# An SSM scan in chunks of 16 positions with u and z carried through DRAM, in a hybrid decoder layer on eight cores

## The chip, the cores and the metric

The kernel runs on the 8 NeuronCores of one Trainium2 chip. Every core works on its own share of the batch (one prompt sequence of 2048 positions and 16 sampling sequences of 8) with the same weights, and the cores don't speak to each other. The metric is the device time of one launch in microseconds, taken on the slowest core.

## The reference

One layer of a hybrid trunk, D = 1024. After a norm, one projection gives four groups of 512 channels, B, C, xc and u. B, C and xc feed a gated causal convolution of 3 taps; u feeds a state-space model (SSM) with 32 groups of 16 channels and 64 complex states each, a GELU z and a gate computed from all of z. Both halves go through one output projection; a SwiGLU of width 2816 and a final norm follow.

```
proj = rms_norm(x) @ w_in                       # [B | C | xc | u], 512 channels each
conv = B * causal_conv3(C * xc)
h_t  = lam_bar * h_{t-1} + B_bar u_t            # per group: 64 complex states, 16 inputs
y_t  = Re(C_ssm h_t) + D * u_t
z    = gelu(y);  ssm = z * sigmoid(z @ w_glu + b_glu)
x    = x + concat(conv, ssm) @ w_out
x    = x + (silu(hn @ w_gate) * (hn @ w_up)) @ w_down,   hn = rms_norm(x)
y    = rms_norm(x)
```

The last states of convolution and scan are outputs too.

## The kernel before, in words

A core's 2176 positions (2048 of the prompt, 128 of sampling) lie in the order (position within a chunk of 8, chunk): column s * 272 + c holds place s of chunk c, with 256 prompt chunks and 16 sampling sequences, each of which is one chunk. So "all chunks at place s" is one stretch of 272 columns.

The stages on TensorE (function tensor, L255) are:

1. Front. Norm, transposition of x (tr, L259) and the projection of u (proj, L281) in five column chunks of 436, from 17 tiles of x as they arrive. ScalarE copies u into UB[j] (j is a block of 128 channels, 8 SSM groups). Meanwhile VectorE builds the tables of the SSM: PB and TB (input tables of the chunk), CLR and CLI (output tables, keys "clr0" to "cli", the last of them the signal that others wait for).
2. Middle. For each block j: cx (L294) projects xc and C in five chunks, VectorE multiplies them (vx, L829); e_prompt (L303) computes what each chunk adds to the state at its end, from UB and the table BLT, 64 matmuls in tiles of 32 rows; VectorE turns, scans over 256 chunks and turns back (scan_part, L861, in two halves hk), which gives the state Z at the start of each chunk; bm (L298) projects B and mix (L841) multiplies it with the convolution; y_out (L365) computes y at each of 8 places: s + 1 matmuls of KT (the response within the chunk, a block of 128 channels with mostly zeros in it) and 8 matmuls of CH on Z. ScalarE applies the GELU (gelu, L593) and writes straight into MIX[4 + j]. b_table (L335) transposes the input tables through TensorE, k_table (L350) makes KT from CLR and CLI in float32. e_sample (L319) does the end states of the sampling sequences.
3. glu (L387), w_out (L399) with the second norm and transposition, gate_up (L410) and down (L425). In the last two TensorE works alone at the front of everything.

The order of work is written out by hand, one list for each engine. PSUM has 8 banks: Banks.turn (L68) makes whoever takes a bank wait for the reader of its last holder. In the middle the rings are: 4 banks (four) for projections and outputs, 4 for the end states. VectorE's list is at its end (first_half, L911, and the loop that calls it), ScalarE's before it (xc, L554; tap, L571, which scales the convolution input into CA before VectorE's taps, L850, add to it). GpSimd's list (L1116) holds the weight loads, which cast from float32, and some table copies: a wait of it holds up every later load. SyncE's list (L1226) holds the loads of x and the stores.

## Time and profile before

| what | value |
|---|---|
| runs, device time | 808.40, 809.97, 853.06 us; median 809.97 |
| profiled execution, span of the slowest core | 806.1 us (all cores 800.7 to 806.1) |
| granted TensorE clock, mean of a core | 0.988 to 0.989 on all eight |
| TensorE busy | 752.6 us, 93% of the span |
| VectorE busy | 373.4 us, 46% |
| ScalarE busy | 256.2 us, 32% |
| GpSimd busy | 63.0 us, 8% |
| DMA | 72.51 MB in 24397 packets, mean 90 GB/s |

A row of the profile gives the line of the kernel (L421), the engine (PE is TensorE's matmul, PEld its weight load, DVE VectorE, ACT ScalarE, POOL GpSimd, SPq the DMA queue of SyncE), the operation, the tile written and the tiles read, the shape and the count. Busy times of one engine can overlap for matmuls, as they are pipelined: the distance between starts tells the throughput. The span is the first to the last instruction of the core. The profiled execution has a span of 806.1 us, the median of the runs is 809.97 us: 3.9 us lie outside the span or between executions. The stages seen from TensorE: the front lasts to 82 us, the middle to 231.5 us, glu and w_out to 312 us, gate_up to 637 us, down to the end.

### The profile page before, as it was taken

Reading aid. Unit: us, or ns where it says so; the run is one execution under the profiler, and the core shown is the slowest. Engines: PE = TensorE matmul, PEld = TensorE weight load, DVE = VectorE, ACT = ScalarE, POOL = GpSimd, SP = SyncE. Lnnn points to the kernel's source line nnn. Section 1 sums busy time; section 2 is a strip of 40 time slices with the busy share of each in tenths; the row PEclk is TensorE's granted clock in tenths of the full one; section 3 lists DMA queues with packets and bytes.
Section 4 is the critical chain, followed back from the end, with each engine's and each line's share of the span. In section 5 each row is a group of like instructions: output and inputs, shape, how many; then the busy total and the mean of one; then the engine's idle time right before and its main releaser. Section 6 shows DMA issues by size and latency. Waiting matters only on the chain.

```text
span 806.1 us, 13070 instructions; the slowest of 8 cores (800.7 to 806.1 us)
## 1 busy us (share of the span) xinstructions
PE 752.6 (93%) x4853; PEld 393.5 (49%) x4876; DVE 373.4 (46%) x543; ACT 256.2 (32%) x488; POOL 63.0 (8%) x97
## 2 busy tenths in 40 slices
PE   1678899999799999999999999999999999999996
PEld 0345555555354555555555555555555444444442
DVE  3779899999935887112222212222221122323332
ACT  6686473454145555111111111111111121111111
POOL 3004060002000001010100100101000000000000
PEclk9998999999799999999999999999999999999999
DMA  8930204115345886242242332422420233333221
GB/s 209 309 83 7 48 4 65 17 24 83 78 106 225 277 244 165 49 76 43 41 78 39 55 64 40 71 48 40 79 40 1 105 105 104 105 105 105 104 99 60
DMA packets 24397, 72.51 MB, mean 90 GB/s; under 512 B 2832, under 2 KB 3856, under 8 KB 24336
## 3 DMA queue, kind: packets, MB, share of 16 engines
q0 software_dynamic: 10368, 24.12, 18.1%
q1 hardware_dynamic: 13680, 47.34, 17.5%
q8 instruction: 41, 0.67, 0.3%
q10 hardware_dynamic: 288, 0.21, 0.1%
q14 instruction: 20, 0.16, 0.1%
HBM read 77.60 MB, written 18.17 MB: 119 GB/s over the span
## 4 chain that ended last, share of the span: by engine, by line
PE 88%; DVE 4%; issue 3%; DMA 2%; ACT 2%; SPq 1%; DVEq 0%; ACTq 0%
PE PSUM L421 40%; PE PSUM L435 20%; PE PSUM L290 13%; PE PSUM L406 7%; DMA XR<-x 2%; PE PSUM L377 2%; PE PSUM L395 2%; PE PSUM L270 1%; PE PSUM L382 1%; PE PSUM L312 1%; DVE S L888 1%; ACT XT L506 1%; ACT JNK L489 1%; PE PSUM L345 1%; DVE XN L801 0%
## 5 line engine op out<-in xcount | busy, mean ns | idle before, releaser
L421 PE MATMUL PSUM<-XT,WGU 128*128 128x436 bf16 (+1 forms) x1760 | 324.0, 347 | 0.0
L421 PEld LDWEIGHTS PSUM<-XT,WGU 128*128 128x128 bf16 x1760 | 171.9, 98 | 151.0
L936 DVE TENSOR_TENSOR ACT<-PSUM,SIL 128x436 bf16<-128x436 f32 (+1 forms) x110 | 67.2, 611 | 252.5 <-PE PSUM L421 252.0
L435 PE MATMUL PSUM<-WD,ACT 128*128 128x512 bf16 x733 | 160.7, 379 | 2.0 <-DVE ACT L936 1.2
L740 ACT ACTIVATE SIL<-PSUM 128x436 f32<-128x436 f32 (+1 forms) x110 | 58.7, 534 | 258.8 <-PE PSUM L421 258.8
L290 PE MATMUL PSUM<-XT,WIN 128*128 128x436 bf16 (+1 forms) x640 | 125.0, 356 | 4.8 <-DVE XT L815 2.7
L435 PEld LDWEIGHTS PSUM<-WD,ACT 128*128 128x128 bf16 x748 | 73.1, 98 | 89.4 <-issue 1.4
L290 PEld LDWEIGHTS PSUM<-XT,WIN 128*128 128x128 bf16 x640 | 62.8, 100 | 62.8 <-issue 12.8
L1108 DVE TENSOR_TENSOR X1R<-PSUM,X1R 128x512 f32<-128x512 f32 x34 | 23.5, 691 | 84.5 <-PE PSUM L435 84.5
L489 ACT ACTIVATE JNK<-X1R 128x1024 bf16<-128x1024 f32 x17 | 18.0, 1057 | 138.4 <-DVE X1R L1108 138.4
L406 PE MATMUL PSUM<-WOUT,MIX 128*128 128x512 bf16 x264 | 60.4, 379 | 0.4
L270 PE MATMUL PSUM<-IDB,XN 128*128 128x128 bf16 x272 | 22.0, 234 | 29.9 <-DVE XN L801 28.3
L406 PEld LDWEIGHTS PSUM<-WOUT,MIX 128*128 128x128 bf16 x272 | 26.1, 98 | 29.0
L1127 POOL DMA_DIRECT2D WGU<-wgu x22 | 11.7, 530 | 358.4 <-PE PSUM L421 255.8
L270 PEld LDWEIGHTS PSUM<-IDB,XN 128*128 128x128 bf16 x272 | 18.8, 105 | 35.5 <-issue 31.3
L1086 DVE TENSOR_TENSOR X<-PSUM,X 128x512 f32<-128x512 f32 x34 | 23.3, 687 | 12.1 <-PE PSUM L406 12.1
L489 ACT ACTIVATE XN<-X 128x1024 bf16<-128x1024 f32 x17 | 18.0, 1057 | 33.0 <-DVE X L1086 33.0
L377 PE MATMUL PSUM<-UB,KT 128*128 128x272 bf16 x144 | 23.9, 296 | 3.8 <-DVE ZPO L907 3.3
L791 DVE RECIPROCAL RS<-RS 128x1 f32<-128x1 f32 (+1 forms) x43 | 6.8, 159 | 37.4 <-ACT RS L494 37.4
L506 ACT CAST XT<-PSUM 128x512 bf16<-128x512 f32 x43 | 23.0, 588 | 1.9 <-PE PSUM L270 1.8
L1113 DVE SCALAR_TENSOR_TENSOR YO<-X1R,RS,G3B 128x1024 f32<-128x1024 f32 x17 | 21.8, 1284 | 2.7 <-DVE RS L791 2.4
L807 DVE SCALAR_TENSOR_TENSOR XN<-X,RS,G2B 128x1024 bf16<-128x1024 f32 x17 | 21.8, 1284 | 2.1 <-DVE RS L791 0.5
(132 smaller groups left out, 522.3 us busy)
## 6 DMA issues: line engine op xcount, KB each, us to landing
WGU<-wgu POOLq DMA_DIRECT2D x22, 512.0 KB, 5.1
XR<-x SPq DMA_DIRECT2D x17, 512.0 KB, 17.0
X<-x SPq DMA_DIRECT2D x17, 512.0 KB, 5.9
x_s<-X SPq DMA_DIRECT2D x17, 512.0 KB, 3.5
X1R<-x_s SPq DMA_DIRECT2D x17, 512.0 KB, 4.1
y<-YO SPq DMA_DIRECT2D x17, 512.0 KB, 2.9
WD<-wd POOLq DMA_DIRECT2D x22, 256.0 KB, 5.9
WIN<-win POOLq DMA_DIRECT2D x16, 256.0 KB, 4.5
```

The source lines that it names most:

```text
L270: mm = e.matmul(PSUM[:, b, kk * 128:(kk + 1) * 128], lhsT=XN[i][:, k * 128:(k + 1) * 128], rhs=IDB[:, :], start=True, stop=True)
L290: mm = e.matmul(PSUM[:, b, 0:hi - lo], lhsT=WIN[i][:, k, :], rhs=XT[:, k, lo:hi], start=(k == 0), stop=(k == 7))
L377: e.matmul(PSUM[:, b, 0:NC_], lhsT=KT[:, j, tau, :], rhs=UB[j][:, (s - tau) * NC_:(s - tau + 1) * NC_], start=(tau == 0), stop=False, skip ...
L406: mm = e.matmul(PSUM[:, b, :], lhsT=MIX[k][:, t * 128:(t + 1) * 128], rhs=WOUT[k][:, half * 512:(half + 1) * 512], start=(k == 0), stop=(k ...
L421: mm = e.matmul(PSUM[:, b, 0:hi - lo], lhsT=WGU[f % 3][:, gi, k, :], rhs=XT[:, k, lo:hi], start=(k == 0), stop=(k == 7))
L435: mm = e.matmul(PSUM[:, b, :], lhsT=ACT_[f][:, t * 128:(t + 1) * 128], rhs=WD[f][:, half * 512:(half + 1) * 512], start=(f == 0), stop=(f ...
L489: e.activation(out=junk, in_=x, func=AF.Square, accum_out=SS[ci][:, t:t + 1]).then_inc(SQ.sem, SQ.up((ci, t)))
L506: e.copy(out=XT[:, hh * 4:hh * 4 + 4, t * 128:(t + 1) * 128], in_=PSUM[:, b, :].rearrange("p (k c) -> p k c", k=4)).then_inc(XTA.sem, XTA. ...
L740: e.activation(out=SIL[n % 2][:, 0:hi - lo], in_=PSUM[:, b, 0:hi - lo], func=AF.Silu).then_inc(SLA.sem, SLA.up((f, q)))
L936: e.tensor_tensor(out=ACT_[f][:, lo:hi], in0=PSUM[:, b, 0:hi - lo], in1=SIL[(5 * f + q) % 2][:, 0:hi - lo], op=MUL).then_inc(ACV.sem, ACV. ...
L1086: e.tensor_tensor(out=xs, in0=PSUM[:, b, :], in1=xs, op=ADD).then_inc(X1V.sem, X1V.up((t, half)))
L1108: e.tensor_tensor(out=xs, in0=PSUM[:, b, :], in1=xs, op=ADD).then_inc(Y1V.sem, Y1V.up((t, half)))
```

## The change

The chunk of the SSM has 16 places, made of two halves of 8, "first" and "second". The columns are ordered as place within the half (8), then first halves of the 128 prompt chunks, the 16 sampling sequences, second halves of the 128 prompt chunks (272 in all). The convolution is as before but for its halo.

- u goes to DRAM (u_s) from UB and comes back as UG[j], where the 128 rows are (channel of the group, place within the half) of one group, and each of the 8 groups has 272 columns: a group's place-and-channel product is then one full-height matmul. z is written in place of UG, goes to DRAM (z_s) and comes back into MIX[4 + j]. store_u, load_u, store_z and load_z stand in SyncE's list; load_z is 8 DMAs of 16 partitions for each j.
- y_out(j, k) does two groups: one Toeplitz matmul of 272 columns and one of 128 (first half on second half) for each, from the table TT, and 8 matmuls of 64 rows with CHT on Z. TT comes from KW through DRAM (k_s), eight DMAs.
- ends(j) replaces e_prompt: 32 full-height matmuls. ends_sample has 64.
- The scan runs over 128 chunks, so Z, the turning tables COS and SIN and S1 to S3 have half the columns, and scan_part has no halves.
- The tables have "near" and "far" parts (multiplied by the 8th power of lambda). Far parts come from lam8 (8 products on GpSimd), far_half (32 small operations on VectorE), far_c (24 products on GpSimd). CHP("last") is signalled after the last of far_c; tap(0) on ScalarE, mix(0, 0) on VectorE and load_z(0) wait for it. k_table makes three banks in place of one.
- GpSimd also takes B8 (six products), the copies into BD, the sampling part of u, the last states and the first six products of the sampling states (zn).
- The ring of TensorE in the middle has 6 banks, ends has 2. glu waits for load_z of all j, and load_z(2) waits for mix(2, 4).

```diff
+NCP = 128
+NSB = 16
+NH1 = NCP + NSB
...
+    u_s = nc.dram_tensor("u_s", [4, 128, NPOS], BF16, kind="Internal").ap()
+    z_s = nc.dram_tensor("z_s", [4, 128, NPOS], BF16, kind="Internal").ap()
+    k_s = nc.dram_tensor("k_s", [512, 384], BF16, kind="Internal").ap()
...
+        ugs = [u_s[j].rearrange("(g h) (s c) -> g (h s) c", g=8, s=8).rearrange("g p c -> p g c") for j in range(4)]
+        zst = lambda j: z_s[j].rearrange("p (g c) -> p g c", g=8)
+        zld = lambda j, g: z_s[j].rearrange("(s h) (g c) -> g h s c", h=16, g=8)[g]
...
+            def b_table(h, ri, ring):
+                e.wait_ge(*(PP(("tb", ri)) if h else TEV(ri)))
+                for g in range(4):
...
+            def k_table():
+                e.wait_ge(*PP("bd"))
+                e.wait_ge(*PV("cli"))
...
+                        for lt, rt, last in ((BD[o], rr, 0), (BD[o + 1], rc, 1)):
+                            mm = e.matmul(out, lhsT=lt[:, a, :], rhs=rt, start=(last == 0), stop=(last == 1),
+                                          tile_position=(0, 32 * k), skip_group_check=True)
...
+            def ends(j):
+                if j == 0:
+                    e.wait_ge(*MKA((0, 1, 3)))
+                e.wait_ge(*LDU[j](0))
...
+                    for k in range(4):
+                        for h, lo in ((1, NH1), (0, 0)):
+                            for g in range(2):
+                                ps = slice(64 * g, 64 * g + 64)
+                                mm = e.matmul(PSUM[ps, 6 + ri, k * NCP:(k + 1) * NCP], lhsT=BLT[:, h, ri, 4 * j + k, ps],
+                                              rhs=UG[j][:, 2 * k + g, lo:lo + NCP], start=(h == 1), stop=(h == 0),
+                                              tile_position=(0, 64 * g), skip_group_check=True)
...
+            def y_out(j, k):
+                z = ZR[j % 2]
+                if k == 0:
+                    e.wait_ge(*LV(("z1", j)))
+                    e.wait_ge(*ZHA(("h", j)))
+                    if j < 2:
+                        e.wait_ge(*ZHA(("c", j)))
+                    if j == 0:
+                        e.wait_ge(*LDT(7))
...
+                    ga = 8 * j + gl
+                    e.matmul(PSUM[:, b, 0:NC_], lhsT=TT[:, ga, 0:128], rhs=UG[j][:, gl, :], start=True, stop=False, skip_group_check=True)
+                    e.matmul(PSUM[:, b, NH1:NC_], lhsT=TT[:, ga, 128:256], rhs=UG[j][:, gl, 0:NCP], start=False, stop=False, skip_group_check=True)
+                for h, lo, n in ((0, 0, NH1), (1, NH1, NCP)):
...
+                        for g, b in enumerate(bb):
+                            ps = slice(64 * g, 64 * g + 64)
+                            mm = e.matmul(PSUM[:, b, lo:lo + n], lhsT=CHT[ps, h, ri, 4 * j + k, :],
+                                          rhs=z[ps, ri, k, 0:n], start=False, stop=(h == 1 and ri == 1),
+                                          tile_position=(64 * g, 0), skip_group_check=True)
...
+            cx(0, 1)
+            b_table(0, 0, six)
             k_table()
-            for q in range(1, 5):
-                cx(0, q)
-                if q < 4:
-                    b_table(q, four)
-            for i in range(4):
-                if i:
-                    bm(i - 1)
-                    y_out(i - 1, four)
-                if i < 3:
-                    for q in range(4):
-                        cx(i + 1, q)
-                    e_prompt(i + 1)
-                    cx(i + 1, 4)
-            e_sample()
-            y_out(3, four)
-            bm(3)
+            cx(0, 2)
+            b_table(0, 1, six)
+            cx(0, 3)
+            cx(0, 4)
+            ends(0)
+            for q in range(5):
+                cx(1, q)
+            ends(1)
+            for q in range(5):
+                cx(2, q)
+            bm(0, 0)
+            ends(2)
+            bm(0, 1)
+            y_out(0, 0)
+            bm(0, 2)
+            y_out(0, 1)
+            bm(0, 3)
+            y_out(0, 2)
+            bm(0, 4)
+            y_out(0, 3)
+            for q in range(5):
+                cx(3, q)
+                if q:
+                    y_out(1, q - 1)
+            ends(3)
+            for q in range(5):
+                bm(1, q)
+                if q:
+                    y_out(2, q - 1)
+            ends_sample(six)
+            for k in range(4):
+                y_out(3, k)
+            for j in range(2, 4):
+                for q in range(5):
+                    bm(j, q)
...
+            xc(1, 0)
+            e.wait_ge(*LDCC(0))
+            halo(0)
+            xc(1, 1)
+            xc(1, 2)
+            xc(1, 3)
+            xc(1, 4)
+            angles(2)
+            tap(0)
+            xc(2, 0)
+            halo(1)
...
+            angles(3)
+            sines(2)
+            sines(3)
+            for k in range(4):
+                gelu(0, k)
+            tap(1)
+            z_h0(2)
+            xc(3, 0)
+            halo(2)
+            for q in range(1, 5):
+                xc(3, q)
+                gelu(1, q - 1)
+            z_h0(3)
+            halo(3)
...
+            def far_half(ri):
+                x, t, op = ((PB[0], PB[1], SUB), (PB[2], PB[3], ADD))[ri]
+                e.wait_ge(*PV(("tb0", "tb1")[ri]))
+                for a in range(16):
+                    if a % 4 == 0:
+                        e.wait_ge(*TEP((ri, a // 4)))
+                    e.scalar_tensor_tensor(out=TBH[0][ri][:, a, :], in0=row(x)[:, a, :], scalar=LPR[:, a, 8:9],
+                                           in1=row(t)[:, a, :], op0=MUL, op1=op).then_inc(
+                        TEV.sem, TEV.up(ri if a == 15 else (ri, a)))
...
+            e.wait_ge(*TEP((1, 3)))
+            tt(f4(CLR), ch8(O_CR), lam_c(LPR), MUL, "clr0")
+            far_half(0)
+            tt(f4(CLI), ch8(O_CR), lam_c(LPI), MUL, "cli0")
+            vx(0, 0)
+            far_half(1)
+            vx(0, 1)
+            e.wait_ge(*TEV(1))
+            tt(f4(CLP), ch8(O_CI), lam_c(LPI), MUL, "clp")
...
+            for i in range(3):
+                k_rows(i)
...
+            for i in range(3):
+                scan_part(i, 0)
+                vx(i + 1, 0)
+                scan_part(i, 1)
+                scan_part(i, 2)
+                vx(i + 1, 1)
+                scan_part(i, 3)
+                vx(i + 1, 2)
+                scan_part(i, 4)
+                vx(i + 1, 3)
+                vx(i + 1, 4)
+                if i == 1:
+                    turn(2)
+                    unturn(2)
+                    turn(3)
+                    unturn(3)
+                    for q in range(5):
+                        mix(0, q)
...
+                if i < 2:
                     taps(i, 1)
-                    vx(i + 1, 2)
-                scan_part(i, 1, 4)
...
             def tap(j):
                 if j == 0:
-                    e.wait_ge(*BTP((3, 3)))
-                    e.wait_ge(*KTM("kt"))
+                    e.wait_ge(*CHP("last"))
...
+            for part in range(5):
+                scan_part(3, part)
+                mix(1, part)
+            taps(2, 1)
+            taps(2, 0)
...
+            e.wait_ge(*PP("bd"))
+            e.wait_ge(*PV("tb1"))
+            e.tensor_copy(out=TBH[1][1][:, :, :], in_=row(PB[2])).then_inc(PP.sem, PP.up(("tb", 1)))
+            for ri in range(2):
+                for q in range(4):
+                    lam8((PB[1], PB[3])[ri], LPI, 4 * q, (PB[2], PB[0])[ri], (ri, q))
...
+            def far_c(q):
...
+                e.tensor_tensor(out=t0, in0=cr, in1=lr, op=MUL).then_inc(CHP.sem, CHP.up(("a", q)))
+                e.tensor_tensor(out=t1, in0=ci, in1=li, op=MUL).then_inc(CHP.sem, CHP.up(("b", q)))
+                e.wait_ge(*CHP(("b", q)))
+                e.tensor_tensor(out=CHT[:, 1, 0, rows, :], in0=t0, in1=t1, op=SUB).then_inc(CHP.sem, CHP.up(("r", q)))
+                e.wait_ge(*CHP(("r", q)))
+                e.tensor_tensor(out=t0, in0=ci, in1=nr, op=MUL).then_inc(CHP.sem, CHP.up(("c", q)))
+                e.tensor_tensor(out=t1, in0=cr, in1=li, op=MUL).then_inc(CHP.sem, CHP.up(("d", q)))
+                e.wait_ge(*CHP(("d", q)))
+                e.tensor_tensor(out=CHT[:, 1, 1, rows, :], in0=t0, in1=t1, op=SUB).then_inc(
+                    CHP.sem, CHP.up("last" if q == 3 else ("i", q)))
...
+            e.tensor_copy(out=CHT[:, 0, 0, :, :], in_=row(CLR)).then_inc(CHP.sem, CHP.up("near_r"))
+            e.tensor_scalar(out=CHT[:, 0, 1, :, :], in0=row(CLI), scalar1=-1.0, scalar2=1.0, op0=MUL,
+                            op1=MUL).then_inc(CHP.sem, CHP.up("near_i"))
+            load_win(10)
+            load_win(11)
+            for j in range(4):
+                e.wait_ge(*STU[j](1))
+            far_c(0)
+            samples(0)
+            far_c(1)
+            samples(1)
+            last_state(0)
+            far_c(2)
+            load_win(12)
+            load_win(13)
+            far_c(3)
+            samples(2)
+            samples(3)
+            last_state(1)
...
+            def store_u(j, half):
+                e.wait_ge(*UBA((j, 3 + half)))
...
+            def load_u(j):
+                if j == 0:
+                    e.wait_ge(*TR((0, 16, 1)))
+                e.wait_ge(*STU[j](1))
+                e.dma_start(out=UG[j][:, :, :], in_=ugs[j]).then_inc(LDU[j].sem, LDU[j].up(0, 16))
...
+            def load_z(j):
+                e.wait_ge(*STZ[j](0))
+                if j == 0:
+                    e.wait_ge(*CHP("last"))
+                if j == 2:
+                    e.wait_ge(*MXV((2, 4)))
+                for g in range(8):
+                    e.dma_start(out=MIX[4 + j][16 * g:16 * g + 16, :].rearrange("p (s c) -> p s c", s=8),
...
+            for s_ in range(8):
+                e.dma_start(out=TT[s_::8, :, :], in_=k_s.rearrange("(g h) x -> h g x", h=16)[
+                    :, :, (8 - s_) * 16:(8 - s_) * 16 + 256]).then_inc(LDT.sem, LDT.up(s_, 16))
+            for j in range(2):
+                store_z(j)
...
+            store_z(2)
+            e.wait_ge(*LV(("z1", 3)))
+            e.wait_ge(*ZPV(3))
             e.dma_start(out=zp_o, in_=ZPO[:, :, :].rearrange("p a b -> p (a b)")).then_inc(STO.sem, STO.up(2, 16))
+            load_x2(0)
+            load_x2(1)
+            store_z(3)
             e.wait_ge(*ZNV("last"))
-            e.dma_start(out=zn_o, in_=ZN[:, :, :, :].rearrange("p a b c -> p (a b c)")).then_inc(
-                STO.sem, STO.up(0, 16))
```

## Rows read from the trace of the kernel before

**Rows 1.** The page: its first line, and TensorE to GpSimd busy.
```profile
span 806.1 us, 13070 instructions; the slowest of 8 cores (800.7 to 806.1 us)
...
PE 752.6 (93%) x4853; PEld 393.5 (49%) x4876; DVE 373.4 (46%) x543; ACT 256.2 (32%) x488; POOL 63.0 (8%) x97
```

**Rows 2.** Busy time by stage: window, length, PE, PEld, DVE, ACT, POOL; clock, DMA.
```profile
82.00:134.00 52.00, 48.62 (x489) 29.44 (x477) 47.20 (x57) 27.55 (x56) 13.90 (x10) 1.00 0.21 35
134.00:195.00 61.00, 61.00 (x555) 32.77 (x555) 59.02 (x80) 31.33 (x53) 4.76 (x9) 1.00 0.26 40
195.00:232.00 37.00, 30.84 (x514) 15.88 (x512) 28.50 (x49) 7.83 (x18) 3.18 (x6) 0.86 0.32 66
```

**Rows 3.** Timeline: start and length in us, engine, line; TensorE in the middle.
```profile
86.67 0.45 PE L360 MATMUL PSUM<-CLR,BDR 128*32 128x128 f32 x8
...
88.63 3.12 PE L290 MATMUL PSUM<-XT,WIN 128*128 128x436 bf16 x16
...
104.14 1.95 PE L345 MATMUL PSUM<-IDH,TB 128*128 128x128 bf16 x32
...
121.66 1.92 PE L312 MATMUL PSUM<-UB,BLT 32*128 32x256 bf16 x64
...
133.80 0.28 PE L377 MATMUL PSUM<-UB,KT 128*128 128x272 bf16 x1
...
141.58 11.96 PE L290 MATMUL PSUM<-XT,WIN 128*128 128x436 bf16 x64
```

**Rows 4.** Groups of instructions: shape, count, busy us, mean ns; idle before, releaser.
```profile
L328 PE MATMUL PSUM<-UB,BLT 32*128 32x16 bf16 x256 | 2.4, 172 | 2.3 <-issue 2.3
```

**Rows 5.** Timeline: GpSimd beside VectorE, at 64 and at 110 us.
```profile
64.32 2.28 DVE L759 TENSOR_TENSOR TB<-PB,PB 128x2048 bf16<-128x2048 f32 x1
...
65.67 1.19 POOL L1166 COPY BDR<-bbr 64x256 f32<-64x256 f32 x1 [0.15 <-POOL NBDI L1159]
...
109.91 1.88 POOL L1183 CAST CH<-CLR 64x2048 bf16<-64x2048 f32 x1 [0.19 <-POOL CH L1176]
...
111.96 2.13 POOL L1185 TENSOR_SCALAR CH<-CLI 64x2048 bf16<-64x2048 f32 x1 [0.17 <-POOL CH L1183]
112.27 1.84 DVE L907 TENSOR_TENSOR ZPO<-S,S 128x2 f32<-128x2 f32 x1
```

**Rows 6.** Timeline: the last table product of VectorE, and two small operations.
```profile
10.26 0.26 DVE L759 TENSOR_TENSOR L9R<-pt,PART 128x144 f32<-128x144 f32 x1
10.44 0.31 DVE L759 TENSOR_TENSOR p<-p,p 128x144 f32<-128x144 f32 x1
...
82.16 2.56 DVE L759 TENSOR_TENSOR CLI<-CLI,CLP 128x2304 f32<-128x2304 f32 x1
```

**Rows 7.** Timeline: the same 32 matmuls warm, and after an idle time.
```profile
42.16 6.05 PE L290 MATMUL PSUM<-XT,WIN 128*128 128x436 bf16 x32 [1.35 <-ACT XT L506]
...
65.47 8.25 PE L290 MATMUL PSUM<-XT,WIN 128*128 128x436 bf16 x32
```

**Rows 8.** Groups of VectorE from 82 to 232 us.
```profile
L857 DVE SCALAR_TENSOR_TENSOR CA<-VX,PARA,CA 128x2176 f32<-128x2176 f32 x8 | 20.7, 2586 | 0.1
L888 DVE TENSOR_TENSOR_SCAN S<-RR,S 128x256 f32<-128x256 f32 x32 | 19.4, 668 | 0.1
...
L893 DVE TENSOR_TENSOR S<-S,COS 128x1024 f32<-128x1024 f32 x8 | 9.7, 1216 | 0.2
```

**Rows 9.** Timeline: a tap on ScalarE, two DMA issues on SyncE, the first glu matmuls.
```profile
142.05 2.10 ACT L580 ACTIVATE CA<-VX,PARA 128x2176 f32<-128x2176 f32 x1
...
211.59 0.81 SPq L1234 DMA_DIRECT2D X<-x  x2
...
231.53 3.66 PE L395 MATMUL PSUM<-MIX,WGLU 128*128 128x436 bf16 x19
```

**Rows 10.** DMA view: packets, MB, share of 16 engines; KB, us to landing.
```profile
q1 hardware_dynamic: 13680, 47.34, 17.5%
...
zno<-ZN SPq DMA_DIRECT2D x1, 256.0 KB, 2.2
```

More of the change, by code:

```diff
@@ L256, in tensor @@
             eight = cycle(range(8))
-            four = cycle(range(4))
+            six = cycle(range(6))
             def tr(ci, t):
@@ L294, in cx @@
             def cx(j, q):
[L295 to L307 removed]
+                proj(six, 8 + j, q, XCA, (j, q))
@@ new lines, in cx, with bm @@
+                proj(six, 4 + j, q, VXV, (j, q))
+            def bm(j, q):
+                if q == 0:
+                    e.wait_ge(*TPV((j, 0)))
+                proj(six, j, q, MXV, (j, q))
+            def b_table(h, ri, ring):
+                e.wait_ge(*(PP(("tb", ri)) if h else TEV(ri)))
+                for g in range(4):
+                    b = next(ring)
+                    for w in BK.turn(b, ("bt", h, ri, g), MKA, (h, ri, g)):
+                        e.wait_ge(*w)
+                    for n in range(4):
+                        mm = e.matmul(PSUM[:, b, n * 128:(n + 1) * 128], lhsT=TBH[h][ri][:, 4 * g + n, :],
+                                      rhs=IDB[:, :], start=True, stop=True)
+                    mm.then_inc(BTP.sem, BTP.up((h, ri, g)))
@@ new lines, in ends, with ends_sample @@
+                mm.then_inc(EP.sem, EP.up(j))
+            def ends_sample(ring):
+                e.wait_ge(*USP(3))
+                b = next(ring)
+                for w in BK.turn(b, "es", ZNV, "last"):
+                    e.wait_ge(*w)
+                for ri in range(2):
+                    for a in range(16):
+                        col = (ri * 16 + a) * NSB
+                        for g in range(2):
+                            ps = slice(64 * g, 64 * g + 64)
+                            mm = e.matmul(PSUM[ps, b, col:col + NSB], lhsT=BLT[:, 1, ri, a, ps],
+                                          rhs=USM[:, 2 * a + g, :], start=True, stop=True,
+                                          tile_position=(0, 64 * g), skip_group_check=True)
+                mm.then_inc(ES.sem, ES.up("es"))
@@ new lines, in y_out @@
+            def y_out(j, k):
[8 more added lines that the diff above has]
+                        e.wait_ge(*CHP("last"))
+                bb = [next(six), next(six)]
+                for g, b in enumerate(bb):
+                    gl = 2 * k + g
+                    for w in BK.turn(b, ("y", j, gl), GEL, (j, gl)):
@@ L662, in scalar @@
             ubs(3)
[L663 removed]
+            masks(1, 0)
+            masks(1, 1)
             sines(0)
             ubs(4)
[L666 to L678 removed]
@@ L714, in scalar @@
-            gelu(3)
+            xc(0, 0)
+            xc(0, 1)
+            masks(0, 0)
+            angles(1)
+            xc(0, 2)
+            masks(0, 1)
+            e.wait_ge(*LDH0(0))
+            for i in range(2):
+                z_const(i)
+                z_h0(i)
+            xc(0, 3)
+            xc(0, 4)
+            sines(1)
+            xc(1, 0)
[5 more added lines that the diff above has]
+            xc(1, 4)
@@ L715, in scalar @@
+            tap(2)
+            for k in range(4):
+                gelu(3, k)
+            tap(3)
             for q in range(5):
@@ L1065, in vector @@
+            taps(2, 1)
+            taps(2, 0)
+            e.wait_ge(*ES("es"))
+            e.wait_ge(*PP("zn"))
+            b = BK.of["es"]
+            znf = PARP[:, 512:1024]
+            e.tensor_tensor(out=znf, in0=PSUM[:, b, :], in1=znf, op=ADD).then_inc(ZNV.sem, ZNV.up("last"))
+            for q in range(5):
+                mix(2, q)
             taps(3, 1)
```

743 lines of the change are left out of this document (307 added, 436 removed).

## The prediction

> **What bounds the kernel now.** I read the page first: TensorE is busy for 752.6 of 806.1 us, VectorE for half of that [rows 1]. The windows by stage say more. From 312 us to the end TensorE works alone and nothing of it changes, so the question is when glu can start: now at 231.5 us [rows 9]. In the middle TensorE is busy for 48.6 of 52 us, 61.0 of 61 and 30.8 of 37, but VectorE for 47.2, 59.0 and 28.5 [rows 2]. So two engines are full at once there, and whoever relieves one must relieve the other. GpSimd is nearly idle, at 13.9, 4.8 and 3.2 us; this is where the change puts much of its new work.
>
> **What TensorE saves.** y_out(0) runs from 133.80 to 141.58 us, 7.8 us [rows 3]. After, a pair of groups is 2 matmuls of 272 columns, 2 of 128 and 8 of half height which run two at a time over 144 or 128 columns: at the rate of the projection (436 columns in 6.05 / 32 = 0.19 us, [rows 7]) some 0.35 + 0.25 us and 0.25 for the changes of tile, 0.9 us, 3.5 us for a j; 4 x 4.3 = 17.1 us saved. ends is 16 steps of 128 columns, 0.9 us, where e_prompt has 1.9 [rows 3]: 3.8 saved. e_sample drops from 256 small matmuls (2.4 us busy and 2.3 of idle time, [rows 4]) to 64: 3.6. The transposition of tables is 64 matmuls, where there were four blocks of 32 at 1.8 us: 3.6. k_table takes 88.63 - 86.67 = 2.0 us for 32 products [rows 3] and gets 64 large and 32 small ones, 4.7: 2.7 lost. In all 25 us of TensorE's work goes. VectorE saves more: the scan's parts have half the columns. Of the rows for 128x1024 products (1.2 us) and scans of 256 columns (0.6 from start to start) [rows 8], a j is now 4 products of 1.13, 4 half ones of 0.6 and 8 scans of 0.34, 9.7 us in place of 19.4, so 39 us less in all.
>
> **But the start of it is a chain of tables, and I follow it in time from the span's start.** It runs through VectorE, GpSimd, TensorE and back.
>
> 1. VectorE finishes the table sum of 2048 columns at 66.6 us [rows 5]. GpSimd now has B8 and BD to make beside VectorE's norms. An operation of GpSimd that reads SBUF and one of VectorE that reads two SBUF tiles shut each other out: the store of 2 elements at 112.27 us took 1.84 us, to the end of GpSimd's operation begun at 111.96, and GpSimd's copy of 256 columns at 65.67 took 1.19 us, until VectorE's product begun at 64.32 was over [rows 5]. The Trainium skill (SBUF — State Buffer, the section on the two separate sides) calls this pair of ports an exclusive lock, held for the whole instruction; by that rule, the trace agrees. I add 1.5 us: 68.1. A copy of 2048 columns, 1.9 as the one at 109.91: 70.0.
> 2. lam8, 8 products of 512 columns on GpSimd. No row has a product of two tiles there. Its one-input row gives 2.13 us for 2048 columns, 0.53 for 512 [rows 5], the lower bound; the copy that was shut out, 1.19 us for 256 columns, gives 2.4, the upper one. I take twice the one-input row, 1.1 us, as there are two inputs to fetch; it is nearer to the lower row, since the upper one contains a wait. The Trainium skill (GPSIMD Engine Reference, Performance versus the Vector engine) measures 4497 ns for 2048 columns; an estimate from it is 1.12 us, and the sum would be 0.6 us longer. 8 x 1.1: 78.8 us. Only then may "clr0" start on VectorE.
> 3. VectorE: six table products at 2.3, 32 operations of 128 columns at 0.22 (two of 144 columns stand 0.18 apart, [rows 6]), two vx at 0.6 (as half a product of 1024): 22.0, so "cli" comes at 100.8, where it came at 84.7 [rows 6]. TensorE is done with cx(0, 0), cx(0, 1) and b_table(0, 0) at 90 and waits. k_table 4.7, and 2.2 for the lower clock after an idle time (32 matmuls took 8.25 us in place of 6.05 after one, [rows 7]): 107.7.
> 4. cx(0, 2) 2.95, vx 0.6, turn and unturn 1.2, k_rows 1.4 (behind that vx, and the next b_table needs its banks), 0.3, two cx 5.9: 120.1. The weight loads 10 and 11 of GpSimd wait for this, and far_c stands behind them in GpSimd's list.
> 5. far_c: 24 x 1.1 = 26.4; 12 waits at 0.17, 2.0; VectorE's operations with two SBUF inputs in its first scan, 7.4, which take turns with it; four weight loads at 0.53, 2.1; samples and a last state 1.0. CHP("last") at 159.0.
> 6. tap(0) 2.1 [rows 9]: 161.1. ScalarE's xc(2, 0) stands behind tap(0), and VectorE's taps(0) too, with the second scan and vx(2, q) behind them. TensorE runs out of banks in cx(2, q) at 145 to 147 us and waits about 20 us there. This is where its saving goes.
> 7. From here VectorE sets the pace: taps 4.9 (2 x 2.45, [rows 8]); scan 9.7, five vx 3.0, turns 2.4, mix 3.0, taps 4.9; scan and vx 12.7; scan and mix 12.7: 53.3. In the middle taps(1) waits for tap(1), which stands behind gelu(0) and so behind TensorE: 4.0. Then y_out(3) 3.5, bm(2) 7.4 and its last mix 0.6. MXV((2, 4)) at 229.9.
> 8. load_z(2) waits for it, then 16 DMAs of z are issued at 0.41 each (0.81 for two, [rows 9]) and land within 2.6 us (zno takes 2.2, [rows 10]): 9.2, so glu starts at 239.1. bm(3) covers 7.4 of it.
>
> The sum: 239.1 - 231.5 = 7.6, and 2.2 for the lower clock, since TensorE stands idle for about 2 us ahead of glu, and an idle time no longer than that stood ahead of the slow matmuls of [rows 7]: 9.8 us later. After glu nothing changes; X2 and G2B are loaded during glu, which takes 15 us. The store and load of u and the eight loads of TT (issued by about 125 us, needed at 170) are hidden by the table chain; without that cover u would be late by the 10 us that they take after 82 us. Span 806.1 + 9.8 = 816 us. The median of the runs shown is 3.9 above the span, so **820 us**.
>
> **The rivals.**
>
> *GpSimd is fast.* At 0.55 us for a product, and with no turns lost between the two engines: tables at 72.9, "cli" at 94.9, ends(0) at 114.0, CHP("last") at 132, before TensorE needs it. TensorE then sets the end: four ends 3.5, fifteen cx 44.3, bm 29.5, y_out 14.0, ends_sample 1.1 make 206.4, the last mix of block 2 at 199.6, z at 208.8. Glu is 22.7 earlier, less 2.2: 790 us. For it: the one-input row; against it: the lock of [rows 5]. Chance 0.22.
>
> *GpSimd is slow.* At 2.4 us a product each of the 32 costs 1.3 us more on the chain, 41.6 in all: 862 us. It is the same mechanism at another price, slower by over 2% (826.2 us, about what a measurement of this kernel can tell from no change) from 1.3 us a product on. At 1.5 it gives 833. Chance 0.23.
>
> *The DRAM trip of z decides.* The 16 DMAs of load_z(2) and load_z(3) move 2048 runs of 544 bytes. If a run takes as long as a packet of the loads now does (17.5% of 16 engines' 806 us over 13680 packets of 3.5 KB, 0.165 us, [rows 10]), they last 2048 x 0.165 / 16 = 21 us and not 7: 820 + 14 = 834 us. It decides from 0.1 us a run on (826 us). Against it: a store of 256 KB lands in 2.2 us [rows 10]. Chance 0.10.
>
> *The matmuls don't get cheaper.* If the half-height pairs did not run side by side, TensorE would lose 3.6 us of the 25; it waits for longer than that, so the time stays 820. This lies within the forecast.
>
> **How the numbers follow.** My forecast, with the cases between that end within 2%: 0.45, likeliest at 820. Faster by over 2% is the first rival, 0.22; slower is the second and third, 0.33. The range reaches down to the fast rival's 790 and up past the third rival and a product of 1.5 us, with some 10 us for the rest of the chain: 788 to 845. The forecast's own range is 800 to 830.
>
> **What would show it.** In the changed profile: TensorE's busy time some 20 us lower; "cli" at about 101 us and k_table right behind it, after an idle TensorE of 10 us; the products of far_c near 1.1 us each, and VectorE's scan operations stretched beside them; ScalarE's tap(0) at about 160, TensorE idle before cx(2, 3) for some 20 us; glu at 239, some 9 us behind the last mix of block 2. It would be wrong if far_c ended before 135 us, if k_table came without a wait, or if glu waited for z for over 10 us with bm(3) done.

## The result, and the profile after

The changed kernel takes 838.3 us against 810.0, a ratio of 1.036 [1.034, 1.037]: 28.4 us more. Forecast were 10 more. Some executions ran at a lower clock on one die and took longer, and the ratios leave them out. In the profiled execution glu starts at 260.56 us; it was at 231.53 [rows 9], and 239.1 was forecast. Behind that start only 1.5 us are different: the 80 matmuls of glu take 16.34 us, not 14.87, at a granted clock of 0.90 in their first 15 us, where it was 1.00. So 29.0 of the 30.5 us by which the span grew lie ahead of glu.

The page: the span, the engines, and queue q1, in which SyncE's transfers run.

```profile
span 836.6 us, 12259 instructions; the slowest of 8 cores (831.9 to 836.6 us)
...
PE 745.4 (89%) x4412; PEld 386.7 (46%) x4412; DVE 344.9 (41%) x516; ACT 239.9 (29%) x484; POOL 109.6 (13%) x152
...
q1 hardware_dynamic: 28928, 58.75, 22.0%
```

Beside [rows 1] TensorE has 7 us less of busy time (its clock is lower in the middle, 0.79 and 0.86 where it was 1.00, so the same matmuls are busy for longer); VectorE has 28 less, GpSimd 47 more. The windows by stage (window, length, PE, PEld, DVE, ACT, POOL; clock, DMA share, GB/s), beside [rows 2]:

```profile
82.00:134.00 52.00, 33.56 (x374) 21.09 (x373) 33.83 (x47) 12.26 (x32) 17.55 (x16) 0.79 0.55 118
134.00:195.00 61.00, 43.16 (x302) 21.96 (x300) 37.88 (x46) 21.37 (x49) 26.06 (x32) 0.86 0.17 30
195.00:232.00 37.00, 26.98 (x286) 15.23 (x286) 28.89 (x45) 10.86 (x29) 6.03 (x14) 0.86 0.40 78
232.00:262.00 30.00, 23.30 (x110) 11.03 (x111) 11.48 (x13) 3.83 (x6) 1.59 (x3) 0.77 1.02 213
```

Where two engines were full, now none is: TensorE is busy for 33.6 of 52 and 43.2 of 61 us, VectorE for 33.8 and 37.9. The kernel has less work and more waiting. The timelines of TensorE, SyncE, VectorE, ScalarE and GpSimd tell for what (in brackets the idle time ahead of the row, and what ended it):

```profile
100.36 0.68 PE L341 MATMUL PSUM<-CLR,BD 128*32 128x128 f32 x8 [13.79 <-DVE CLI L796]
...
159.06 3.06 PE L300 MATMUL PSUM<-XT,WIN 128*128 128x436 bf16 x8 [9.93 <-ACT XC L597]
166.61 7.95 PE L300 MATMUL PSUM<-XT,WIN 128*128 128x436 bf16 x32 [4.49 <-DVE VX L901]
...
232.65 0.38 PE L393 MATMUL PSUM<-UG,TT 128*128 128x272 bf16 x1 [6.37 <-DVE PARP L1083]
...
250.43 10.18 PE L300 MATMUL PSUM<-XT,WIN 128*128 128x436 bf16 x40 [6.05 <-DVE CA L921]
260.56 16.34 PE L414 MATMUL PSUM<-MIX,WGLU 128*128 128x436 bf16 x80
```

```profile
245.18 11.24 SPq L1358 DMA_DIRECT2D MIX<-z_s  x16
```

```profile
76.79 2.29 DVE L796 TENSOR_TENSOR CLR<-PARP,LPR 128x2048 f32<-128x2048 f32 x1 [9.90 <-POOL PB L1158]
...
127.88 9.02 DVE L947 TENSOR_TENSOR_SCAN S<-RR,S 128x128 f32<-128x128 f32 x8
...
167.77 2.63 DVE L947 TENSOR_TENSOR_SCAN S<-RR,S 128x128 f32<-128x128 f32 x8
...
189.28 5.07 DVE L921 SCALAR_TENSOR_TENSOR CA<-VX,PARA,CA 128x2176 f32<-128x2176 f32 x2 [2.86 <-ACT CA L618]
...
210.67 0.61 DVE L901 TENSOR_TENSOR VX<-PSUM,XC 128x432 f32<-128x432 f32 x1 [3.10 <-PE PSUM L300]
...
226.82 5.07 DVE L921 SCALAR_TENSOR_TENSOR CA<-VX,PARA,CA 128x2176 f32<-128x2176 f32 x2 [2.31 <-ACT CA L618]
231.81 0.68 DVE L1083 TENSOR_TENSOR PARP<-PSUM,PARP 128x512 f32<-128x512 f32 x1
...
244.48 0.61 DVE L911 TENSOR_TENSOR MIX<-PSUM,CA 128x432 bf16<-128x432 f32 x1 [0.85 <-PE PSUM L300]
```

```profile
156.39 2.11 ACT L618 ACTIVATE CA<-VX,PARA 128x2176 f32<-128x2176 f32 x1 [14.41 <-POOL CHT L1175]
```

```profile
140.13 1.57 POOL L1167 TENSOR_TENSOR CT<-CLR,LPR 128x512 f32<-128x512 f32 x1
...
144.70 1.04 POOL L1172 TENSOR_TENSOR CT<-CLI,NL8R 128x512 f32<-128x512 f32 x1
```

In order of time: VectorE waits 9.9 us for lam8, TensorE 13.8 for cli ahead of k_table, ScalarE's tap(0) 14.4 for the last far_c, with TensorE's cx(2, q) behind it. These were forecast. Not forecast were two waits at the end of the middle: y_out(3) stands 6.4 us behind PARP, the sum that frees the bank of ends_sample, and bm(3) 6.05 us behind CA, taps(3). And z, whose 16 loads are issued from 245.2 to 256.4 and take 3.9 us or more to land (6.4 in the median), is there only as bm(3) ends, between 259.9 and 260.6. On four of the other cores glu waits 0.5 to 1.7 us for it.

### The profile page after: what moved, and what is told of

Its sections match the earlier page's. It is cut to its first block, busy times and chain, and to the rows that moved or that the text cites. A ratio compares the mean times of both kernels' runs of the same rounds, so it can differ in the third digit from the quotient of the medians.

```text
span 836.6 us, 12259 instructions; the slowest of 8 cores (831.9 to 836.6 us)
## 1 busy us (share of the span) xinstructions
PE 745.4 (89%) x4412; PEld 386.7 (46%) x4412; DVE 344.9 (41%) x516; ACT 239.9 (29%) x484; POOL 109.6 (13%) x152
## 4 chain that ended last, share of the span: by engine, by line
PE 78%; DVE 10%; issue 4%; POOL 4%; ACT 3%; DMA 1%; DVEq 0%; ACTq 0%; POOLq 0%
PE PSUM L440 39%; PE PSUM L454 19%; PE PSUM L300 7%; PE PSUM L425 7%; PE PSUM L414 2%; DVE S L947 2%; DVE CA L921 2%; PE PSUM L280 1%; ACT JNK L529 1%; DVE TB L872 1%; DMA PARA<-para 1%; DVE XN L838 1%; PE PSUM L341 1%; POOL PB L1158 1%; ACT CA L618 1%
## 5 line engine op out<-in xcount | busy, mean ns | idle before, releaser
L300 PE MATMUL PSUM<-XT,WIN 128*128 128x436 bf16 (+1 forms) x640 | 137.7, 377 | 29.3 <-ACT XC L597 9.9
L300 PEld LDWEIGHTS PSUM<-XT,WIN 128*128 128x128 bf16 x640 | 64.8, 104 | 95.0 <-issue 48.4
L1148 POOL DMA_DIRECT2D WGU<-wgu x22 | 11.6, 528 | 344.2 <-PE PSUM L440 255.8
L425 PEld LDWEIGHTS PSUM<-WOUT,MIX 128*128 128x128 bf16 x272 | 26.1, 98 | 28.9
L921 DVE SCALAR_TENSOR_TENSOR CA<-VX,PARA,CA 128x2176 f32<-128x2176 f32 x8 | 19.9, 2483 | 20.9 <-ACT CA L618 20.5
L1107 DVE TENSOR_TENSOR X<-PSUM,X 128x512 f32<-128x512 f32 x34 | 23.4, 687 | 12.1 <-PE PSUM L425 12.1
L597 ACT COPY XC<-PSUM 128x436 f32<-128x436 f32 (+1 forms) x20 | 10.5, 523 | 60.2 <-PE PSUM L300 34.5
L838 DVE SCALAR_TENSOR_TENSOR XN<-XR,RS,G1B 128x1024 bf16<-128x1024 f32 x17 | 22.3, 1345 | 2.5 <-DVE RS L828 1.4
```

Source lines behind the costliest of these rows:

```text
L300: mm = e.matmul(PSUM[:, b, 0:hi - lo], lhsT=WIN[i][:, k, :], rhs=XT[:, k, lo:hi], start=(k == 0), stop=(k == 7))
L425: mm = e.matmul(PSUM[:, b, :], lhsT=MIX[k][:, t * 128:(t + 1) * 128], rhs=WOUT[k][:, half * 512:(half + 1) * 512], start=(k == 0), stop=(k ...
L838: e.scalar_tensor_tensor(out=XN[u % 4][:, :], in0=XR[u % 10][:, :], scalar=RS[0][:, u:u + 1], in1=G1B[:, :], op0=MUL, op1=MUL).then_inc(XN ...
L921: e.scalar_tensor_tensor(out=caf[j], in0=vf[:, k * NC_:k * NC_ + 8 * NC_], scalar=PARA[:, A_CW + 3 * j + k:A_CW + 3 * j + k + 1], in1=caf[ ...
L1107: e.tensor_tensor(out=xs, in0=PSUM[:, b, :], in1=xs, op=ADD).then_inc(X1V.sem, X1V.up((t, half)))
```

## The experiments

Ratios are to the kernel before, run beside each of them; a thousandth is 0.8 us, and the intervals reach about 1.5 us to either side, so that gains of 4 and 5 us can't be told apart. Gains are against the changed kernel's 1.0357. Theory A to begin with was that GpSimd, tap(0) and cx(2, q) set the pace; its rival, that the late waits do. The first four runs take away one wait each, then all.

**tap(0) freed from far_c.** The temporaries of far_c get a smaller place (2 x [128, 4, 8, 16], used again from one far_c to the next), so that tap(0) waits for two stores of u in place of the last far_c:

```
 def tap(0):
-    e.wait_ge(*CHP("last"))
+    e.wait_ge(*STU[2](1)); e.wait_ge(*STU[3](1))
```

> The products and sums of GpSimd's far_c get temporaries of their own in a smaller space, reused from product to product, so that ScalarE's tap(0) waits for the second and third u groups' stores and no longer for GpSimd's last far_c. Theory A (the serial chain GpSimd, tap(0), cx(0) sets the end of the middle): tap(0) at about 142 instead of 156.4 us, cx(2,3) and everything behind it 10 to 14 us earlier, the run 10 to 14 us below the changed kernel's 838.3. Theory B (the later waits set it: the ring bank of the end samples, taps(3), the trip of z): mix(0,0) still waits for far_c's last sum at 156, VectorE's four mixes keep their pace, and the run gains 0 to 4 us.

1.0295 [1.0276, 1.0313]: 5 us less, where A wanted at least 10 and its rival at most 4. VectorE's timeline shows where the rest went:

```profile
131.11 9.03 DVE L948 TENSOR_TENSOR_SCAN S<-RR,S 128x128 f32<-128x128 f32 x8
...
158.88 7.23 DVE L948 TENSOR_TENSOR_SCAN S<-RR,S 128x128 f32<-128x128 f32 x8
```

tap(0) came 11.3 us earlier (145.1). The second scan now runs beside far_c and takes 7.2 us and not 2.6, and taps(0) takes 5.95 us and not 5.07; the second scan ends at 166.1, only 4.3 us earlier, and glu starts 4.8 us earlier. The wait was gone and became a stretch of the work. The late waits didn't take the gain: they are as long as before (6.37 us ahead of y_out(3), 6.09 ahead of bm(3)).

**The end samples late** on TensorE:

```
-ends_sample(six)
 for k in range(4): y_out(3, k)
+ends_sample(six)
```

> TensorE computes the end samples behind y_out(3) and no longer ahead of it, so the bank that y_out(3) and bm(2) reuse isn't one that VectorE frees only with the sum behind taps(2). Theory A: the 6.4 us wait ahead of bm(2) at 224.9 to 231.3 falls to about 3 (bm(2) then waits for taps(2)'s products themselves), the clock stays warmer, and the run gains 3 to 6 us. Theory B: the trip of z (load_z behind VectorE's mix(2,4) at 245, z there at 260) sets glu's start whatever TensorE does before it: VectorE's mix(2) comes earlier by the same 3 us, so the gain is at most 3; none if VectorE was itself the last.

1.0361 [1.0345, 1.0378]: nothing. y_out(3) no longer waits, but bm(2) waits 3.0 us for taps(2) itself, bm(3) 6.05 for taps(3) again, and glu starts at 261.2. Of the 6.4 us only 2.7 were the bank's: on every core bm(2) starts 8.3 us behind the start of the last mix of block 1, and not 11.1. They are lost again: bm(2) takes 9.0 us or more on all cores and not 8.0 to 8.2 as on six of eight, at a lower clock, and glu waits for z on six cores, up to 3.3 us.

```profile
234.95 9.87 PE L300 MATMUL PSUM<-XT,WIN 128*128 128x436 bf16 x40 [3.04 <-DVE CA L921]
```

**taps(3) ahead of mix(2)** on VectorE:

```
+taps(3, 1); taps(3, 0)
 for q in range(5): mix(2, q)
-taps(3, 1); taps(3, 0)
```

> VectorE computes taps(3) ahead of mix(2), so bm(3) doesn't wait behind five mixes. Theory A (bm(3)'s 6.05 us wait is on the path to glu): glu starts 4 to 6 us earlier, the run 4 to 6 below 838.3. Theory B (the trip of z sets glu's start): mix(2,4) and so load_z comes later by taps(3)'s 5 us or stays where bm(2)'s end sets it, glu starts at 260 to 265, the run is the same to 4 us slower.

1.0408 [1.0389, 1.0427]: 4 us more by the ratio, 2.4 by the medians. bm(3) is free, and now the wait shows that it had hidden:

```profile
262.01 17.17 PE L414 MATMUL PSUM<-MIX,WGLU 128*128 128x436 bf16 x80 [9.68 <-DMA MIX<-z_s]
```

**All of these**, and `CA` of group 2 in the place of UG(0) and UG(1), so that SyncE needn't wait for mix(2) (tap(2) then waits until z of the first two groups is stored):

```
 load_z(2):
-    e.wait_ge(*MXV((2, 4)))
+    e.wait_ge(*MXV((1, 4)))
```

> The edits of the three runs above together, and ScalarE's tap sums for group 2 at a place of their own, so that the last two loads of z wait for VectorE's mix(1) instead of mix(2). Theory A (these four waits are what the middle loses): glu starts at about 238 to 243 instead of 260.6, the run is 815 to 822. Theory B (GpSimd's far_c sets mix(0) and thereby all that follows): glu starts at 250 or later, the run is 826 or more.

1.0299 [1.0283, 1.0315], neither theory's number: with bm(2) and bm(3) done by 240, TensorE stands 12.9 us for z.

```profile
226.40 20.74 SPq L1365 DMA_DIRECT2D MIX<-z_s  x16
```

```profile
252.69 17.64 PE L414 MATMUL PSUM<-MIX,WGLU 128*128 128x436 bf16 x80 [12.85 <-DMA MIX<-z_s]
```

The loads start 19 us earlier, and their issue takes 20.7 us instead of 11.2. The window of 225 to 235 us has the DMA engines busy for 1.04 of the time at 224 GB/s. Of the transfers issued from 217 to 235 us (the residual tiles X, w_out, WGLU, the first gate weights, and the first of z) the DMA view gives the KB of one and the median us to landing:

```profile
WOUT<-wout POOLq DMA_DIRECT2D x4, 256.0 KB, 13.7
X<-x SPq DMA_DIRECT2D x2, 512.0 KB, 15.4
...
MIX<-z_s SPq DMA_DIRECT2D x8, 68.0 KB, 17.9
WGLU<-wglu POOLq DMA_DIRECT2D x4, 128.0 KB, 18.9
```

The next run asks whether it is this crowd that holds z up, or the trip in its small runs.

**The trip of z first**, beside all of the above. SyncE:

```
 store_z(2)
-...zp_o; load_x2(0); load_x2(1)
 store_z(3)
-...zn_o
 load_z(2); load_z(3)
+...zp_o; wait LDZ[3](7); load_x2(0); load_x2(1); ...zn_o
```

and GpSimd waits for LDZ[3](7) ahead of load_wout(7).

> The run with all four edits, and the trip of z's last two groups issued ahead of the other transfers: SyncE stores and loads z of groups 2 and 3 before it loads the residual tiles, the sample outputs and the second gain, and GpSimd holds back its loads of w_out 7, w_out 6 and the first gate weights until z has landed. Theory A (z's 16 loads wait in DMA engines that the prefetches fill, share 0.99 at 225 to 262 us): z lands at 232 to 238, glu starts when TensorE's bm(3) ends, about 241 instead of 252.7, the run falls 8 to 12 us below that of all four edits, ratio 1.015 to 1.020. Theory B (the trip itself, in its packets of 544 bytes, is what takes the time): z lands at 248 or later, and the run falls by under 4 us.

1.0148 [1.0118, 1.0179], 12 us less than the run before: theory A, the crowd and not the trip by itself.

```profile
229.33 9.02 SPq L1366 DMA_DIRECT2D MIX<-z_s  x16
```

```profile
242.06 14.87 PE L414 MATMUL PSUM<-MIX,WGLU 128*128 128x436 bf16 x80
```

The same 16 loads are issued in 9.0 us and are there when bm(3) ends; glu waits for nothing (on five other cores 0.4 to 1.6 us). From the first issue to SyncE's next load, which waits for z, the trip takes 12.1 us here and up to 15.4 on the other cores; in the run before it was 24 to 26 us, on every core, until glu could start. The Trainium skill (DMA: Bandwidth & Descriptors, Issuing engines are not separate DMA queues) says that transfers from SyncE, ScalarE and GpSimd all run on the same 16 engines and interleave there; these two runs agree.

**The last two waits by themselves**: the changed kernel with taps(3) first, CA of group 2 moved and z first.

> The changed kernel with taps(3) ahead of mix(2), the tap sums of group 2 at a place of their own (so that the loads of z wait for VectorE's mix(1)), and the trip of z issued ahead of the other transfers; tap(0), the end samples and k_table as in the changed kernel. It takes the last two waits of the middle by themselves. If bm(3)'s wait for taps(3) (6.05 us) and the trip of z (ready at about 260) hide each other, so that either alone gave nothing, both together let glu start when TensorE has gone through bm(2) and bm(3) without a stop: about 235 + 17 = 252 instead of 260.6, the run 7 to 10 us below the changed kernel's, ratio 1.023 to 1.027. If the earlier chain sets the end, under 3 us, ratio above 1.032.

The two executions that count took 828.2 and 827.6 us against 807.8, 1.025, too few for an interval. glu starts at 252.1 us, as worked out. taps(3) alone cost 2 to 4 us, both together give about 9: z's trip had hidden what taps(3) first would give. That z first alone gives nothing is argued from the 6.05 us that bm(3) waits for taps(3); no run shows it. Nor does a run take the crowd away alone, without the earlier start that CA's new place allows.

**far_c earlier.** `load_win(10)` and `load_win(11)`, for whose slots GpSimd waits 15.1 us ahead of far_c(0), come later:

```
-load_win(10); load_win(11)
 far_c(0); samples(0); far_c(1)
+load_win(10); load_win(11)
```

> GpSimd issues the input-projection weight loads 10 and 11 behind far_c(1) and no longer ahead of far_c(0), so far_c can start at 104 us, right behind the copies of the near table, instead of at 121.1 us; nothing else is moved. Theory A (VectorE's chain behind far_c sets the middle, and TensorE's idle time ahead of cx(2,3) is that chain): the last far_c ends at about 139 us instead of 156, tap(0) at 142, and as in the run that freed tap(0) the time falls by about 5 to 12 us, to a ratio of 1.021 to 1.030. Theory B (the end is set by the trip of z beside the prefetches, whatever comes earlier): under 3 us, ratio 1.032 or more.

1.0305 [1.0287, 1.0323], 4 us, at the low edge of theory A. far_c(0) and far_c(1) ran at 106 to 121 us, but in GpSimd's list last_state(0) stands ahead of far_c(2), and it waits for VectorE's first scan:

```profile
135.26 0.36 POOL L1186 TENSOR_TENSOR ZPO<-S,S 128x4 f32<-128x4 f32 x2 [10.41 <-DVE S L953]
```

The last far_c ended at 151.9 and not 139: a wait of 2.8 us in the changed kernel became one of 10.4. With no product of GpSimd beside it, the first scan took 2.64 us here.

**far_c on VectorE**, and no longer in GpSimd's list:

```
 tt(f4(CLI), f4(CLI), f4(CLP), ADD, "cli", "clq")
+for q in range(4): far_c(q)
```

> The 24 products and sums of far_c are VectorE's, right behind cli, where VectorE idles 10.4 us, and no longer GpSimd's; nothing else is moved. Theory A (GpSimd's slow products and the stretching of VectorE beside them are the price): they take 24 x 0.6 = 14.5 us, to 115 us; scan(0) falls from 9.0 to about 2.6 us, tap(0) isn't late, scan(1) is done at about 157 instead of 176 us, the run falls by 12 to 19 us, to a ratio of 1.012 to 1.021. Theory B (later waits absorb it: the bank of the end samples, taps(3), the trip of z beside the prefetches): by 5 to 8 us as in the run that freed tap(0), ratio 1.026 to 1.030.

1.0275 [1.0257, 1.0293], 6.6 us: the rival's number, but not for its reason. tap(0) comes 7.0 us earlier (149.4) and glu 6.5, so the late waits absorb nothing; the price is paid ahead of tap(0). The scans take 2.6 us both. But the 24 operations take 20 us and not 14.5: one that depends on the one before starts 0.8 us after it, not 0.6, and two ran beside GpSimd's copies of the near table (2.4 and 2.2 us). k_rows stand behind them, and TensorE waits for the banks of k_table:

```profile
123.87 1.54 PE L320 MATMUL PSUM<-IDB,TB 128*128 128x128 bf16 x12 [12.82 <-DVE KW L890]
```

**far_c and lam8 on VectorE**, with z first and the first four edits. On VectorE, besides:

```
+for ri in range(2):
+    for q in range(4): lam8(...)
 tt(f4(CLR), ch8(O_CR), lam_c(LPR), MUL, "clr0")
```

> The edits of the run before, and far_c and the eight lam8 products on VectorE, so that GpSimd computes no two-input product in the middle. Theory A (the stretch of VectorE and the wait for GpSimd are what is left of the loss): glu starts about 10 us (far_c) and 5 us (lam8: 8 x 0.6 instead of 8 x 1.0 us, and VectorE doesn't wait from 66.9) earlier than in the run before, at about 226 to 230, the run is 800 to 806 us on the scale of the kernel before at 810, ratio 0.988 to 0.996. Theory B (TensorE's work and its clock bind once VectorE is earlier): ratio 1.000 to 1.010.

1.0106 [1.0078, 1.0133], 3 us under the run without these two, where some 15 were expected. TensorE waits 11.3 us for cli and then 13.2 for KW. Work put into an idle time of VectorE is not free if a later instruction of its list is waited for.

**k_table late.** What remained was TensorE's wait for cli, with cx(0, 2) to cx(0, 4) and ends(0) queued behind it though they don't need it:

```
 b_table(0, 0, six)
-k_table()
 cx(0, 2); b_table(0, 1, six); cx(0, 3); cx(0, 4); ends(0)
+k_table()
```

and on VectorE vx(0, 2) and vx(0, 3) between the table sums, k_rows behind the first scan.

> The changed kernel with that one move of k_table alone. Theory A: scan(0) and far_c start 15 to 18 us earlier, far_c ends at about 140, and of this what the later waits leave comes out: the es bank and taps(3) shift with VectorE, the trip of z beside the prefetches absorbs some, so 8 to 15 us less, ratio 1.017 to 1.026. Theory B (the trip of z beside the prefetches sets the end): under 5 us less, ratio above 1.029.

1.0196 [1.0183, 1.0210]: 13 us of the changed kernel's 28 with this move alone. tap(0) comes 13.9 us earlier and glu 13.0.

The same with z first and the four edits:

> The run that issued the trip of z first (ratio 1.0148, with all four edits), and TensorE's k_table behind ends(0) instead of ahead of cx(0,2), with VectorE's vx(0,2) and vx(0,3) between the last table sums. TensorE then has projections to do while VectorE makes cli, scan(0) starts at about 103 us instead of 121, GpSimd's weight loads 10 and 11 don't wait, and far_c starts at about 106 instead of 121. Theory A (TensorE's 13.8 us wait for cli, which the change made, is the largest part of what is left): glu starts 15 to 20 us earlier than in that run (242 us), at 222 to 227, ratio 0.990 to 0.998, faster than both kernels. Theory C (VectorE's own work from 76 to 240 us binds and the gap only moves): glu at 236 or later, ratio 1.008 or more.

0.9968 [0.9956, 0.9979], faster than both kernels, than the one before by 0.3%. k_table runs at 103 us behind ends(0) without a wait, GpSimd's weight loads don't wait either, and far_c starts at 107.9 instead of 121.1. glu starts at 228.3, once more behind z, for which it waits 2.3 us. TensorE's longest wait is now for KW:

```profile
120.82 13.39 PE L300 MATMUL PSUM<-XT,WIN 128*128 128x436 bf16 x56 [8.62 <-DVE KW L892]
```

And with lam8 on VectorE:

> As the first of these, and the eight lam8 products on VectorE, which waits for them from 67 to 77 us. They take 5 to 6.6 us there instead of 8 to 9 after a copy of 2 us on GpSimd, so cli and all behind it come 2 to 4 us earlier: ratio 0.002 to 0.005 below that of the first, if VectorE's chain is still the bound; the same if TensorE's is.

0.9940 [0.9928, 0.9953], 803.1 us against 808.1: 2.3 us less again. The products took 6.6 us (the first ones beside GpSimd's copy) in place of 8.1. The page of this kernel, the best one, and two of its windows:

```profile
PE 733.5 (92%) x4389; PEld 382.6 (48%) x4412; DVE 356.2 (44%) x524; ACT 238.9 (30%) x484; POOL 105.8 (13%) x144
```

```profile
82.00:134.00 52.00, 41.88 (x453) 24.21 (x452) 44.07 (x53) 17.55 (x43) 30.85 (x31) 0.90 0.63 118
134.00:195.00 61.00, 49.78 (x380) 26.49 (x378) 46.99 (x61) 21.63 (x59) 17.93 (x20) 0.97 0.26 53
```

glu starts at 227.0 us. TensorE's busy time is 19 us under [rows 1], near the 20 forecast; in these two windows it still idles for 21 us, so of 19 us of saved work some 5 reach the time.

## Why the prediction was wrong

The sign of the forecast (slower) held, the size didn't: 28 us and not 10. That 838 lies within the widest range given, 788 to 845, is luck: its upper end stood for a product of GpSimd at 1.5 us or for packets that cost 0.165 us, and neither was so. The chain up to tap(0) was right and the chain behind it was not. In spans: tap(0) ended 2.6 us ahead of the forecast; from there to the last mix of block 2 it took 17.8 us more than allowed; from there to glu 6.3 more; the clock behind it cost 0.7 less. Together 20.8, and the span grew by 30.5 where 9.8 were forecast. By its steps:

- Steps 1 to 3 held. lam8 ran from 68.6 to 76.7 us (to 78.8 in the forecast), cli was done at 100.1 (100.8), k_table took 6.9 us after an idle TensorE.
- Step 4 held: ends(0) at 119.96 us (120.1).
- Step 5 held in its end and not in its terms. The products of far_c took 1.04 us alone and up to 1.57 beside VectorE, the sums 1.26 (1.1 forecast), the last ended at 156.3 (159.0). But the 7.4 us that far_c was to lose to VectorE's first scan were about 2: the 24 operations add up to 28.9 us, four times the undisturbed last group to 26.9. The loser was VectorE, whose eight scans took 9.0 us and not 2.6. That the end came out near the forecast is in part luck.
- Step 6 held in its place: tap(0) from 156.4 to 158.5; TensorE idle behind it for 14.4 us in two parts, not 20.
- **Step 7 failed: "From here VectorE sets the pace".** From the end of tap(0) to the last mix of block 2 it allowed 68.8 us; 86.6 passed. Two things were missing.
  - VectorE did not set the pace alone. Up to the last mix of block 1 it stood idle for 12.9 us, where 4.0 were allowed: 4.4 us for bm(0, q), which stand between the pairs of y_out(0), 2.9 for tap(1), and 5.6 for cx(3, q), between the pairs of y_out(1), and for ends(3) behind them. Those mixes ended at 224.5, 66.0 us behind tap(0) and not 57.3: 8.7 us of the 17.8.
  - Between these mixes and bm(2) only y_out(3) was counted, 3.5 us. But bm(2) waits for taps(2), and taps(2) for tap(2), and both can start only when the mixes are done: at 231.8 they were through, 7.3 us later. The sum of the end samples and the rest of y_out(3) came on top, and bm(2) started at 235.0; at a lower clock it took 9.4 us and not 7.4. That is the other 9.1 us. The 6.4 us that y_out(3) waited for the bank of the end samples are for the most part the same wait for taps(2): without the bank bm(2) started 2.7 us earlier behind the mixes, and the time was the same. (In a ring of six banks such a wait stands in no line of y_out, but in what was put into the ring six banks earlier.)
  - bm(3) was left out as something that waits: taps(3) stood behind all five mixes of block 2, 6.05 us.
- **Step 8 failed in its terms**: 9.2 us was set for the loads of z, and from the last mix of block 2 to glu it was 15.5 us. The issue took 11.2 us (0.70 each; 0.41 was read from two loads of X in [rows 9], at a time when the DMA engines were busy for 0.27 of it) and a landing 6.4 in the median, not 2.6. The transfers of that stage, though each was known, weren't counted. But they explain the smaller part: with z first and the later ones held back the trip still took 12.1 to 15.4 us over the cores, and in the changed kernel no more than 14.7 to 16.5. How much of the rest is due to w_out and WGLU, issued ahead of z there too, no run shows. "bm(3) covers 7.4 of it" was right for the wrong reason: bm(3) covered everything, since it was as late itself.
- The 2.2 us for the clock were 1.5, and the idle time behind them stood ahead of bm(3) and not of glu.

None of the three signs named for being wrong appeared: far_c ended after 135 us, k_table waited, and glu waited for z by 1.7 us at most. No sign had been set for step 7.

The rival of the DRAM trip had the right place and the wrong mechanism. The packets are cheap: 15248 more of them in queue q1 added 22.0% x 836.6 x 16 - 17.5% x 806.1 x 16 = 688 us over 16 engines, 0.045 us each in the mean, and it decides only from 0.1 on. In the run with the four edits it was the order of issue that made z late, by 12 us; in the changed kernel, by the ranges of step 8, order accounts for some 1 to 2 us in the mean of the cores. The rivals of a slow and of a fast GpSimd are out at 1.04 us a product. The matmuls did get cheaper: a pair of y_out took 0.8 us (176.99 to 177.77), with 0.9 forecast.

Where the 28 us come from, as the runs divide it: 13 go with the place of k_table (run alone), about 9 with taps(3) and z together, 5 with tap(0) alone. They don't simply add up; the end samples and the weight loads gave 0 and 4 alone, and the combination of z, k_table and the four edits 31.

## What to carry to other kernels

Before a table or a constant is moved to an idle engine, look in each list it touches for what stands behind it: here TensorE's projections stood behind k_table without needing it, and moving that one call, with the lines of VectorE's list that go with it, was worth 13 us. Where two waits end at the same instant, taking one away can give nothing or a loss (taps(3) alone +2 to +4 us, with z -9). A long wait in a timeline isn't yet a cost: taking away the 6.4 us for a bank gained nothing, as the next matmuls waited for taps(2) anyway. And a transfer on the critical path is better issued ahead of the prefetches, with them held back until it has landed: that was worth 12 us in the run with the four edits.
